# Placing the buffers of a one-core two-block transformer kernel anew in the SBUF

**Profiler page.** One profiled execution on the slowest core, in us unless ns is written; L12 is line 12 of the kernel. 1 busy time (PEld: TensorE's weight loads), 2 busy tenths in 40 slices (PEclk: granted clock), 3 DMA queues, 4 the chain that ended last, 5 costly groups with the idle time before them and its releaser, 6 DMA issues.

```text
span 2076.7 us, 23876 instructions
## 1 busy us (share of the span) xinstructions
PE 2026.9 (98%) x9404; PEld 1628.4 (78%) x9404; DVE 1121.6 (54%) x1127; ACT 746.0 (36%) x792; POOL 563.4 (27%) x509
## 2 busy tenths in 40 slices
PE   7999999999999999999999999999999979999996
PEld 5766778888877888878888878788988858888885
DVE  4697345555555436445545555783435464545445
ACT  5565332222234433332222234445552343222322
POOL 1100289991000000189991002523210100000000
PEclk9999999999999999999999999999999989999998
DMA  5400144432222221144432223312123212322221
GB/s 187 132 21 1 61 162 162 157 126 101 89 74 88 77 102 42 61 162 160 147 138 92 89 81 127 95 59 82 62 82 102 102 42 101 102 90 99 94 101 41
DMA packets 32349, 202.01 MB, mean 97 GB/s; under 512 B 3824, under 2 KB 3952, under 8 KB 9488
## 3 DMA queue, kind: packets, MB, share of 16 engines
q1 hardware_dynamic: 25552, 168.44, 23.7%
q0 software_dynamic: 6720, 32.51, 5.0%
HBM read 191.50 MB, written 2.10 MB: 93 GB/s over the span
## 4 chain that ended last, share of the span: by engine, by line
PE 95%; DVE 2%; ACT 2%; issue 0%; DMA 0%; DVEq 0%; SPq 0%; ACTq 0%
PE ps L255 26%; PE ps L257 26%; PE ps L256 26%; PE ps L612 3%; PE ps L367 2%; PE ps L599 1%; PE ps L1506 1%; PE ps L286 1%; PE ps L288 1%; PE ps L287 1%; PE ps L1057 1%; PE ps L1322 1%; PE ps L587 1%; PE ps L588 1%; PE ps L1490 1%; PE ps L1065 1%
## 5 line engine op out<-in xcount | busy, mean ns | idle before, releaser
L217 ACT ACTIVATE w_hi<-w_raw 128x2048 fp32r<-128x2048 f32 x144 | 275.7, 1914 | 704.2 <-PE ps L257 704.0
L225 DVE TENSOR_TENSOR w_lo<-w_raw,w_hi 128x2048 fp32r<-128x2048 f32 x140 | 324.2, 2315 | 189.8 <-ACT w_hi L217 188.2
L255 PE MATMUL ps<-h_hi,w_hi 128*128 128x512 f32 x944 | 379.8, 402 | 7.9 <-DVE h_lo L419 4.0
L257 PE MATMUL ps<-h_hi,w_lo 128*128 128x512 f32 x944 | 371.8, 394 | 0.0
L256 PE MATMUL ps<-h_lo,w_hi 128*128 128x512 f32 x944 | 371.8, 394 | 0.0
L377 POOL TENSOR_TENSOR sq<-sq 128x1024 f32<-128x1024 f32 x9 | 31.6, 3511 | 871.9 <-ACT sq L351 728.9
L1306 POOL TENSOR_SCALAR ada_t<-ada_w,prm 128x256 f32<-128x256 f32 x192 | 228.7, 1191 | 10.7 <-DMA ada_w<-in_ada 9.8
L255 PEld LDWEIGHTS ps<-h_hi,w_hi 128*128 128x128 f32 x944 | 180.2, 191 | 51.4 <-issue 15.5
L257 PEld LDWEIGHTS ps<-h_hi,w_lo 128*128 128x128 f32 x944 | 179.5, 190 | 38.7
L256 PEld LDWEIGHTS ps<-h_lo,w_hi 128*128 128x128 f32 x944 | 180.1, 191 | 37.1 <-issue 1.2
L255 PE MATMUL ps<-m_xhi,w_hi 128*128 128x512 f32 x512 | 204.1, 399 | 0.0
(11 more groups left out here) (295 smaller groups left out, 3212.3 us busy)
## 6 DMA issues: line engine op xcount, KB each, us to landing
w_raw<-in_wb SPq DMA_DIRECT2D x154, 1024.0 KB, 4.9
ada_w<-in_ada POOLq DMA_DIRECT2D x24, 1024.0 KB, 5.3
a_sw<-a_g POOLq DMA_DIRECT2D x20, 128.0 KB, 2.8
x<-in_xT SPq DMA_DIRECT2D x4, 512.0 KB, 5.6
out_T<-x SPq DMA_DIRECT2D x4, 512.0 KB, 2.8
x_rot<-x_g POOLq DMA_DIRECT2D x12, 128.0 KB, 3.1
b_k<-b_k POOLq DMA_DIRECT2D x4, 256.0 KB, 5.3
b_kl<-b_kl POOLq DMA_DIRECT2D x4, 256.0 KB, 6.7
```

What stands on the lines that cost most here:

```text
L217: act.activation(w_hi[:, slot], w_raw[:, slot], ACT.Copy).then_inc(hi_done, 1)
L225: dve.tensor_tensor(w_lo[:, slot], w_raw[:, slot], w_hi[:, slot].bitcast(F32), ALU.subtract).then_inc(split_done, 1)
L255: pe.matmul(out, w[0], h[0], start=start, stop=False)
L257: return pe.matmul(out, w[1], h[0], start=False, stop=stop)
```

**Timings so far.**

- time, median of 3 runs: 2079.18 us (2077.65 to 2080.54)
- profiled execution: 2078.46 us, span 2076.7 us
- PE busy: 2026.9 us (98%), 9404 matmuls
- DVE, ACT, POOL busy: 1121.6 us (54%), 746.0 us (36%), 563.4 us (27%)
- chain that ended last: PE 95%, DVE 2%, ACT 2%
- granted clock in 480 to 530 us and in 1830 to 1880 us: 1.00 and 1.00

**Reference program.**

```python
for i in range(DEPTH):                       # DEPTH = 2
    hn = rmsnorm(h, norm_mix[i])
    if i % N_MIXERS == 0:
        h = h + attention_mixer(hn, attn_w_qkv[j], attn_q_norm[j], attn_k_norm[j], attn_w_o[j], rope)
    else:
        h = h + gla_mixer(hn, gla_w_in[j], gla_w_gate_up[j], gla_b_gate[j], gla_out_norm[j], gla_w_o[j])
    h = h + sq_relu_mlp(rmsnorm(h, norm_mlp[i]), mlp_w_in[i], mlp_w_out[i])
...
mod = (c_act @ w_ada[l] + b_ada[l])[:, None, :]
sh1, sc1, g1, sh2, sc2, g2 = jnp.split(mod, 6, axis=-1)
h = _rmsnorm(x, norm_g[l, 0]) * (1.0 + sc1) + sh1
y = _hybrid_mixer(h, w_in[l], b_gate[l], rel_table[l], b_forget[l], w_branch[l], w_out[l], cos, sin)
x = x + g1 * _rmsnorm(y, norm_g[l, 1])
h = _rmsnorm(x, norm_g[l, 2]) * (1.0 + sc2) + sh2
y = _conv_ffn(h, w_up[l], conv_w[l], conv_b[l], w_down[l])
x = x + g2 * _rmsnorm(y, norm_g[l, 3])
```

**Patch.** The buffers are declared in another order. The split activations and weights (h_hi, h_lo, w_hi, w_lo) now begin at 0 and end at 64 KB. The stage buffers follow from 64 KB, with the split operands first in most stages: m_hi to m_xlo at 64 to 112 KB, f_hi and f_lo at 64 to 80 KB, x_yhi to x_mlo at 64 to 120 KB; a_q2 of attention starts behind its scratch, above 124 KB. Of 94.5 KB a `stage_room` is reserved for them, and x, w_raw, the constants and the rows of the norms come after it, from 158.5 KB. p_turned, which shared the room of h_hi and h_lo, still does. No instruction, semaphore or transfer differs.

```diff
@@ -71,6 +71,7 @@
     PRM[_name] = _at
     _at += _n
 N_PRM = _at
+STAGE_ROOM = 96768 // 4
 
 IDENT, HALVES, ROT_A, ROT_B, CAUSAL, ADMIT = (P * i for i in range(6))
 RESET = 6 * P
@@ -86,14 +87,75 @@
             return ctx.enter_context(nc.semaphore(name))
 
 
-        x = sb("x", [P, KT, S])
-        with ExitStack() as scope:
-            p_turned = sb("p_turned", [P, KT, S], F32, scope)
+        h_at = ExitStack()
+        p_turned = sb("p_turned", [P, KT, S], F32, h_at)
+        h_at.close()
         h_hi = sb("h_hi", [P, KT, S], F32R)
         h_lo = sb("h_lo", [P, KT, S], F32R)
-        w_raw = sb("w_raw", [P, 2, 2048])
         w_hi = sb("w_hi", [P, 2, 2048], F32R)
         w_lo = sb("w_lo", [P, 2, 2048], F32R)
+
+        with ExitStack() as scope:
+            at_ = {n: sb(n, s, d, scope) for n, s, d in [
+                ("a_kh", [P, 4, S], F32R), ("a_kl", [P, 4, S], F32R), ("a_v", [P, TT, 4, P], F32), ("a_nmax", [P, 64], F32)]}
+            with ExitStack() as s2:
+                at_.update({n: sb(n, s, F32, s2) for n, s in [
+                    ("a_sq", [P, 1024]), ("a_g", [P, 2, 1024]), ("a_sw", [P, 2, 1024]), ("a_rot", [P, 2, 1024]), ("a_rs", [P, 1024]),
+                    ("a_cos", [P, S]), ("a_sin", [P, S])]})
+            with ExitStack() as s2:
+                at_.update({n: sb(n, s, F32, s2) for n, s in [
+                    ("a_pad0", [P, 2, 1024]), ("a_o", [P, 2, S]), ("a_pad1", [P, 1024]), ("a_inv", [P, S])]})
+            sb("a_pad2", [P, 9, 1024], F32, scope)
+            at_["a_q2"] = sb("a_q2", [P, 16, S], F32R, scope)
+        with ExitStack() as scope:
+            ml = {n: sb(n, s, d, scope) for n, s, d in [
+                ("m_hi", [P, 2, 2, S], F32R), ("m_lo", [P, 2, 2, S], F32R), ("m_xhi", [P, KT, S], F32R), ("m_xlo", [P, KT, S], F32R),
+                ("m_r", [P, 2, 1024], F32),
+                ("ada_w", [P, 2, 2048], F32), ("ada_t", [P, 2, 256], F32), ("ada_acc", [P, HALF_ADA, 256], F32)]}
+        with ExitStack() as scope:
+            gl = {n: sb(n, s, F32, scope) for n, s in [
+                ("g_v", [P, TT, D]), ("g_a", [P, 2, TT, P]), ("g_q", [P, 2, GLA_H, S]), ("g_k", [P, 2, GLA_H, S]), ("g_r", [P, KT, S]),
+                ("g_dec", [P, 2, GLA_H, NCH]), ("g_tot", [P, GLA_H, NCH]), ("g_dec2", [P, 2, GLA_H, TT])]}
+            with ExitStack() as s2:
+                gl.update({n: sb(n, s, F32, s2) for n, s in [
+                    ("g_x", [P, GLA_H, S]), ("g_t", [P, GLA_H, S]), ("g_z", [32, S]), ("g_up", [32, 2, S])]})
+            with ExitStack() as s2:
+                gl.update({n: sb(n, s, F32, s2) for n, s in [
+                    ("g_s", [P, 2, TT, GLA_DV]), ("g_kd", [P, 2, S]), ("g_kt", [P, 2, TT, P])]})
+        with ExitStack() as scope:
+            mx = {n: sb(n, s, d, scope) for n, s, d in [("x_yhi", [P, 6, S], F32R)]}
+            with ExitStack() as s2:
+                mx.update({n: sb(n, s, F32, s2) for n, s in [("x_pad", [P, 2, S]), ("x_braw", [P, 4, 256])]})
+            mx["x_ylo"] = sb("x_ylo", [P, 6, S], F32R, scope)
+            with ExitStack() as s2:
+                mx.update({n: sb(n, s, d, s2) for n, s, d in [
+                    ("x_mhi", [P, KT, S], F32R), ("x_mlo", [P, KT, S], F32R), ("x_m", [P, 2, 1024], F32)]})
+            with ExitStack() as s3:
+                mx.update({n: sb(n, s, F32, s3) for n, s in [("x_qi", [P, 2, S]), ("x_ki", [P, 1, S])]})
+            mx.update({n: sb(n, s, d, scope) for n, s, d in [("b_q2", [P, 4, S], F32R), ("b_k2", [P, 4, S], F32R)]})
+            with ExitStack() as s3:
+                mx["x_sq"] = sb("x_sq", [P, 2, 1024], F32, s3)
+            mx.update({n: sb(n, s, d, scope) for n, s, d in [("b_kl", [P, 4, S], F32R), ("b_v", [P, TT, 4, P], F32),
+                ("c_v", [P, TT, 2, P], F32), ("x_o", [P, 2, S], F32), ("x_r4", [P, S], F32)]})
+            with ExitStack() as s2:
+                mx.update({n: sb(n, s, F32, s2) for n, s in [
+                    ("x_g", [P, 1024]), ("x_rot", [P, 1024]), ("x_cos", [P, S]), ("x_sin", [P, S])]})
+            mx["x_gate0"] = sb("x_gate0", [P, 3, 1024], F32, scope)
+            with ExitStack() as s2:
+                mx.update({n: sb(n, s, F32R, s2) for n, s in [("c_q2", [P, 4, S]), ("c_kh", [P, 1, S]), ("c_kl", [P, 1, S])]})
+            mx["x_gate1"] = sb("x_gate1", [P, 3, 1024], F32, scope)
+            with ExitStack() as s2:
+                mx["x_mask"] = sb("x_mask", [P, 9 * P], F32, s2)
+            mx["x_mask_r"] = sb("x_mask_r", [P, 9 * P], F32R, scope)
+        with ExitStack() as scope:
+            ff = {n: sb(n, s, d, scope) for n, s, d in [
+                ("f_hi", [P, 2, 2, S], F32R), ("f_lo", [P, 2, 2, S], F32R),
+                ("f_c", [P, 2, 1024], F32), ("f_r", [P, 2, 1024], F32), ("f_pad", [P, 8, 1024], F32), ("y", [P, KT, S], F32),
+                ("f_prm", [P, 2, 8], F32)]}
+        sb("stage_room", [P, STAGE_ROOM], F32)
+
+        x = sb("x", [P, KT, S])
+        w_raw = sb("w_raw", [P, 2, 2048])
         with ExitStack() as scope:
             sb("con_pad0", [P, HALVES], F32, scope)
             con_r = sb("con_r", [P, 2 * P], F32R, scope)
@@ -121,64 +183,6 @@
             return con[:, at:at + P]
 
 
-        def scoped(specs):
-            with ExitStack() as scope:
-                return {n: sb(n, s, d, scope) for n, s, d in specs}
-
-        with ExitStack() as scope:
-            at_ = {n: sb(n, s, d, scope) for n, s, d in [
-                ("a_q2", [P, 16, S], F32R), ("a_kh", [P, 4, S], F32R), ("a_kl", [P, 4, S], F32R),
...
-        ml = scoped([
-            ("m_hi", [P, 2, 2, S], F32R), ("m_lo", [P, 2, 2, S], F32R), ("m_r", [P, 2, 1024], F32),
-            ("ada_w", [P, 2, 2048], F32), ("ada_t", [P, 2, 256], F32), ("ada_acc", [P, HALF_ADA, 256], F32),
-            ("m_xhi", [P, KT, S], F32R), ("m_xlo", [P, KT, S], F32R)])
...
-                    ("x_mhi", [P, KT, S], F32R), ("x_mlo", [P, KT, S], F32R), ("x_m", [P, 2, 1024], F32)]})
...
-        ff = scoped([
-            ("y", [P, KT, S], F32), ("f_hi", [P, 2, 2, S], F32R), ("f_lo", [P, 2, 2, S], F32R),
-            ("f_c", [P, 2, 1024], F32), ("f_r", [P, 2, 1024], F32), ("f_prm", [P, 2, 8], F32)])
```

**Effect.** Faster: a run takes 1.3% less time than it did.

The changed kernel takes 2052.65 us (median, 2050.62 to 2053.0), the kernel before 2078.68 us beside it: a ratio of 0.987 (95% interval 0.9857 to 0.9883), 26.0 us less. The profiled execution took 2053.0 us, its span is 2051.3 us.

The account below looks back on a forecast made before the run. TensorE was taken to bound the kernel, with no gap in its work. 1312 groups of three matmuls at 0.020 us each gave 26 us less, so 2053 us, between 2048 and 2062 us.

Parts of the forecast that it names:

- TensorE sets the end: Whole kernel: it waits for TensorE, busy for 98% of the span and carrying 95% of the chain that ended last.
- only its rate could change: Whole kernel: no instruction added or removed, only addresses differ, so the question is whether an address changes the matmuls' rate.
- The sum: MLPs, feed-forward stage and mixer: 512 + 512 + 176 + 112 groups, 1312 in all, times 0.020 us is 26 us.
- the 64 of attention's output projection: Attention's output projection: 64 groups, operand ending above 124 KB, may give 1 us more or nothing.
- The step that failed: Stage matmuls: the extra 0.020 us a group goes with where the moving operand lies, above 113 KB or off round starts.
- Two readings of the slow operands: MLP and feed-forward moving operands: above 113 KB, or starting off a round multiple of bytes; 0.700 against 0.680 us a group.
- The strongest rival that was named: h_hi's 944 groups go to 0.700 us with weights directly behind, others gain nothing: 19 us more, 2098 us; slower 0.02.

**Why the prediction was right, and where its reason was not.**

The forecast was 2053 us (2048 to 2062); the changed kernel takes 2052.65 us.

**The main cause.** A group of three 512-column matmuls takes 0.680 us where the moving operand starts a multiple of 256 bytes from the loaded weights, and 0.687 to 0.703 us at the seven other distances in steps of 32 bytes that were tried. Before, the buffers of the single stages (the MLPs, the feed-forward layer, the mixer's merge, attention's output projection) stood off by 96 bytes more than a multiple (0.700 us), because constants and parameters of uneven sizes lay between; after, by none. Pads of 160 bytes ahead of the MLP's and the feed-forward stage's buffers, with everything else of the old layout kept, gave 2057.53 us against 2079.84 us for the kernel before beside it. Pads of 32 bytes in the same places of the new layout took the time back to 2075.26 us.

**That TensorE sets the end, and that only its rate could change, held.** It was busy for 98% of the span before and after and carried 95% and then 94% of the chain that ended last; its busy time fell by 26.1 us where the time fell by 26.0.

**The sum held.** The 1312 groups of three matmuls in the MLPs, the feed-forward layer and the mixer's merge were counted at 0.020 us each, 26 us, and the 64 of attention's output projection as 1 us or nothing. All 1376 went from 0.700 to 0.680 us, which makes 27.5 us. Some 1.5 us of that does not show in the time. In the two traces the matmuls that sum the norms' squares on TensorE, which wait for ScalarE and VectorE, took that much longer (31.8 us busy and 10.5 us of waiting before them, then 32.9 and 10.9); but other stretches moved by as much either way, so the cause stays open. One address was misread on the way: m_xhi, said to begin at 163 KB, lies at 167 KB by that count; no term hangs on it.

**The step that failed is what the rate was put down to.** Two readings of the slow operands were offered, that they lie high in the SBUF or that their start is not a round multiple of bytes, and the change was said to mend both. Height has no part: attention's operand lay above 128 KB before and after and went from 0.700 to 0.680 us, and with the 160-byte pads the MLP's operands are fast at 132,736 bytes and up. A round start by itself is not enough: a pad of 32 bytes in the old layout put the operands of the MLPs and the feed-forward layer on multiples of 256 bytes and left the time at 2078.12 us. The reading that fits every run is the distance from the weights, by what it leaves when divided by 256. The new order of declaration has only sizes that are multiples of 256 between the weights and the operands that count, attention's among them. It was chosen for region and round starts; that it brought the right distance as well, and so the forecast time, was luck.

**The strongest rival that was named was close to the mechanism, but by the wrong measure.** It feared that h_hi, the moving operand of 944 groups that were fast before, would slow down because the weights come nearer, to 2098 us. The distance went from 49,152 to 32,768 bytes, both multiples of 256, and h_hi stayed at 0.680 us. With the weights and the stage buffers moved by 128 bytes against it, h_hi went to 0.697 to 0.700 us while the stage operands kept 0.680 to 0.681, and the kernel took 2070.57 us. That is 18 us more than the changed kernel (17 when each is set against the kernel before that ran beside it), where 944 groups at 0.017 to 0.020 us make 16 to 19.

**What stays open** is why the distance matters. Weights are loaded while matmuls run (after the change the loads are busy for 79% of the span and the matmuls for 98%), and the MLP's weight loads kept their 188 ns; that the two reads meet in some part of the memory that repeats every 256 bytes fits this, but no run shows it. The Trainium skill, page "SBUF — State Buffer", section "A bandwidth-pool intuition that's wrong (but worth ruling out)", gives TensorE a second, independent read port for its weight loads. The measurement differs in effect: with the weights and the stage buffers moved by 128 bytes, the groups of h_hi, which did not move, slowed from 0.680 to 0.700 us.

**What to carry to other kernels.**

Where a kernel is bound by back-to-back matmuls, read the period from the starts of the matmuls, by moving operand; equal shapes at unequal periods and the same granted clock pointed at the addresses here. For matmuls of 512 columns like these, place moving operands and weights a multiple of 256 bytes apart (easily done by declaring small, unevenly sized buffers last), and check it on the addresses of the compiled program, since a buffer of 32 bytes ahead of them cost 1.1% here. Before giving such a gain to a region of memory, undo it with a pad of a few bytes.

**What the runs showed of the hardware.**

- The rate of back-to-back matmuls of 128 x 128 weights by 512 columns depended on the distance of the two operands in the SBUF: 0.680 us for three at a multiple of 256 bytes (odd or even), 0.687 at 64 bytes more, 0.700 to 0.703 at 32, 96, 128, 160, 192 and 224 bytes more.
- The region of the SBUF did not matter: 0.680 and 0.700 us were both seen below and above 128 KB.
- Matmuls of 256 columns with w_hi and w_lo moving and h_hi and h_lo loaded did not share this cost: three took 0.360 us at a multiple of 256 bytes and 0.356 us at 128 bytes off it.
- The Trainium skill, page "SBUF — State Buffer", section "Operand start alignment", asks that an operand start at a multiple of its element size, as a rule of what is legal; the legal starts tried here differ by up to 3.4% in the time of the 512-column matmuls (0.680 to 0.703 us for three).
